# FFN 1 opened by input columns instead of token rows, in one decoder layer on one core

**Profiler page.** How to read it: one execution, slowest core, us unless ns; L and a number is a source line. 1 busy time by engine, 2 the same in 40 slices (tenths; PEclk the granted TensorE clock), 3 DMA queues, 4 the chain that set the end, 5 groups by cost and what they waited for, 6 DMA issues and landing times. The chain is left out here.

```text
span 2366.5 us, 29312 instructions
## 1 busy us (share of the span) xinstructions
PE 2208.2 (93%) x10707; PEld 1840.8 (78%) x10707; DVE 1526.2 (64%) x2163; ACT 965.3 (41%) x1882; POOL 797.5 (34%) x650
## 2 busy tenths in 40 slices
PE   8999999999997999799998899896999999999993
PEld 7788888878785888688886888685788888877782
DVE  6777777656666414687887577736754455468667
ACT  3433333222225112877876466514533333322222
POOL 2466655454440000133211000003244444454443
PEclk9999999999997999799998999998999999999997
DMA  6254445464440410300000000312122222264442
GB/s 253 90 187 161 160 161 171 153 201 151 141 135 27 140 47 28 100 1 1 1 1 1 1 1 1 112 40 107 63 84 92 92 81 80 89 217 135 146 142 107
DMA packets 169123, 230.86 MB, mean 98 GB/s; under 512 B 15696, under 2 KB 114064, under 8 KB 168983
## 3 DMA queue, kind: packets, MB, share of 16 engines
q1 hardware_dynamic: 160920, 199.65, 25.4%
q0 software_dynamic: 8064, 29.36, 3.6%
HBM read 193.32 MB, written 35.66 MB: 97 GB/s over the span
## 5 line engine op out<-in xcount | busy, mean ns | idle before, releaser
L642 POOL TENSOR_TENSOR ffn_raw_u<-ffn_raw_u,ffn_gate 128x1024 f32<-128x1024 f32 x44 | 117.6, 2673 | 148.7 <-DMA ffn_raw_u<-in_ffn_wd 148.7
L642 POOL TENSOR_TENSOR ffn_raw_g<-ffn_raw_g,ffn_gate 128x1024 f32<-128x1024 f32 x44 | 112.0, 2545 | 111.8 <-DMA ffn_raw_g<-in_ffn_wd 106.1
L682 PE MATMUL ffn_banks<-ffn2B_wd_hi,ffn2B_h_hi 128*128 128x512 f32 x352 | 139.1, 395 | 7.7 <-DVE ffn2B_h_lo L662 7.1
L682 PE MATMUL ffn_banks<-ffn1B_wd_hi,ffn1B_h_hi 128*128 128x512 f32 x352 | 138.8, 394 | 2.8 <-DVE ffn1B_h_lo L662 2.8
L682 PE MATMUL ffn_banks<-ffn1B_wd_lo,ffn1B_h_hi 128*128 128x512 f32 x352 | 137.7, 391 | 0.0
L682 PE MATMUL ffn_banks<-ffn1B_wd_hi,ffn1B_h_lo 128*128 128x512 f32 x352 | 137.6, 391 | 0.0
L682 PE MATMUL ffn_banks<-ffn2B_wd_hi,ffn2B_h_lo 128*128 128x512 f32 x352 | 137.3, 390 | 0.0
L682 PE MATMUL ffn_banks<-ffn2B_wd_lo,ffn2B_h_hi 128*128 128x512 f32 x352 | 137.1, 389 | 0.0
L594 DVE TENSOR_TENSOR ffn2A_u<-ffn2A_u,ffn_banks 128x512 f32<-128x512 f32 x64 | 43.9, 686 | 128.1 <-PE ffn_banks L560 121.6
L2149 ACT ACTIVATE nsaa_exps<-nsaa_scores,nsaa_neg_max 128x64 f32<-128x64 f32 (+8 forms) x192 | 107.9, 576 | 16.1 <-DVE nsaa_neg_max L2180 15.6
L963 DVE SCALAR_TENSOR_TENSOR late_part_late<-ada_rows,far_silu_c,late_part_late 128x1024 f32<-128x1024 f32 x56 | 103.6, 1850 | 14.8 <-DMA ada_rows<-in_w_ada 14.8
(11 more groups left out here) (400 smaller groups left out, 6719.4 us busy)
## 6 DMA issues: line engine op xcount, KB each, us to landing
ada_rows<-in_w_ada POOLq DMA_DIRECT2D x56, 512.0 KB, 4.7
ffn_raw_g<-in_ffn_wg SPq DMA_DIRECT2D x44, 512.0 KB, 3.7
ffn_raw_u<-in_ffn_wu SPq DMA_DIRECT2D x44, 512.0 KB, 5.1
ffn_raw_g<-in_ffn_wd SPq DMA_DIRECT2D x44, 512.0 KB, 3.6
ffn_h_raw<-hidden SPq DMA_DIRECT2D x88, 256.0 KB, 3.6
ffn_raw_u<-in_ffn_wd SPq DMA_DIRECT2D x44, 512.0 KB, 3.6
early_w<-in_w_ada SPq DMA_DIRECT2D x16, 512.0 KB, 7.3
mix_in_w_raw<-in_w_in SPq DMA_DIRECT2D x32, 247.0 KB, 2.6
```

Of the source, the lines that this page charges most:

```text
L642: pool.tensor_tensor(self.wd(n), self.wd(n), self.gate[:, :], ALU.mult).then_inc(self.gated, 1)
L682: last = pe.matmul(self.banks[:, at, :], h[m][:, i * P:(i + 1) * P], w[m][:, e * HALF:(e + 1) * HALF], start=(f == 0 and p == 0), stop=(f ...
```

**Starting point.**

- median of 3 runs: 2368.81 us (2366.44 to 2371.56)
- the profiled execution: its time, its span: 2368.27 us, 2366.5 us
- TensorE (PE) busy: 2208.2 us, 93% of the span
- VectorE (DVE) busy: 1526.2 us, 64%
- ScalarE (ACT) busy: 965.3 us, 41%
- GpSimd (POOL) busy: 797.5 us, 34%
- first slice of the span (59 us): DMA: 253 GB/s

**Task.**

```python
mod = jax.nn.silu(c) @ w_ada[l] + b_ada[l]
sh1, sc1, g1, sh2, sc2, g2, sh3, sc3, g3 = jnp.split(mod[:, None, :], N_MOD, axis=-1)
u = x * (1.0 + sc1) + sh1
x = layer_norm(ALPHA * x + 0.5 * (1.0 + g1) * swiglu(u, ffn1_wg[l], ffn1_wu[l], ffn1_wd[l]), ln_g[l, 0], ln_b[l, 0])
# swiglu(u, wg, wu, wd) = (silu(u @ wg) * (u @ wu)) @ wd
# x is 1024 x 1024, wg and wu are 1024 x 2816, w_ada is 1024 x 9216, all float32
```

**Change tried.** For FFN 1 the quarters are turned in the order (0, 2, 1, 3): input columns 0 to 511 of all tokens first, then columns 512 to 1023. The loads of `w_ada` and of x, the scale sums, the shift sums and the modulation are each cut into two halves by input columns. Four products that need only the first half (b11 and t3, for f = 0 and 1) come before the turns of the second half, with the second half's sums between them. The second half's turns use four banks instead of six. The blends lie in the memory in another order. FFN 2 keeps the order by rows.

```diff
+class ByColumns:
+    lineup = ("b11", "t3", "b21", "t1", "t2", "t4", "b22")
+    opening = tuple((int(x[0]), x[2:]) for x in ("0 b11", "0 t3", "1 b11", "1 t3", "0 b21", "1 b21", "0 t1", "0 t2", "1 t1", "0 t4",
+                                                 "1 t2", "0 b22", "1 t4", "1 b22"))
+    quarters = (0, 2, 1, 3)
+    temps = ("t3", "t1", "t2", "t4")
+    late_banks = (1, 5, 3, 7)
...
-            for name in ("a22", "s4", "a11", "s2", "s1", "a12", "s3"):
+            for name in ("a22", "s4", "s2", "s1", "a11", "s3", "a12"):
...
     def _(sp):
...
-        for k in range(DC):
-            for v in range(EARLY):
-                sp.dma_start(early_w[:, v, k, :], w_src[:, k, v * D:(v + 1) * D]).then_inc(w_in[v][k], 16)
-            if k == 3:
-                ffn.load(sp, 0)
...
+        for h in range(2):
+            for k in range(DC):
+                for v in range(EARLY):
+                    sp.dma_start(early_w[:, h, v, k, :],
+                                 w_src[:, k, v * D + h * HALF:v * D + (h + 1) * HALF]).then_inc(w_in[h][k], 16)
+                if k == 3 and h == 0:
+                    ffn.load(sp, 0)
+                if k == 1 and h == 1:
+                    ffn.load_next(sp, 0)
+            for t in range(2):
+                tiles, cols_of = slice(4 * t, 4 * t + 4), slice(h * HALF, (h + 1) * HALF)
+                sp.dma_start(x_early[:, tiles, cols_of], x_src[:, tiles, cols_of]).then_inc(x_in[2 * h + t], 16)
...
     def _(act):
...
-        opening_act(ffn, act, uf, scale, shift)
+        for k in range(2 * KC):
+            ffn.place(act, uf, k, scale, shift)
+        for k in range(KC):
+            ffn.round_blend(act, uf, "s3", k)
+        ffn.keep_p1(act, 0)
+        ffn.round_weight(act, 1, "b11")
+        ffn.round_weight(act, 1, "t3")
+        ffn.keep_p1(act, 1)
+        act.wait_ge(modulated, 4)
+        for k in range(KC):
+            ffn.place(act, uf, 2 * KC + k, scale, shift)
+            ffn.round_blend(act, uf, "a12", k)
+        for k in range(KC):
+            ffn.place(act, uf, 3 * KC + k, scale, shift)
+        ffn.round_weight(act, 1, "b21")
+        for k in range(KC):
+            ffn.round_blend(act, uf, "s1", k)
...
     def _(dve):
...
+        for k in range(DC):
+            weigh_early(0, k)
+        modulate(0)
+        for w in ffn.plan.lineup:
+            ffn.split_first(dve, w)
+        for k in range(KC):
+            ffn.round_blend_here(dve, uf, "a11", k)
+            ffn.split_blend(dve, uf, "a11", k)
+        for k in range(KC):
+            ffn.make_s3(dve, uf, k)
+        for k in range(KC):
+            ffn.split_blend(dve, uf, "s3", k)
+        for k in range(DC):
+            weigh_early(1, k)
...
+        modulate(1)
+        for k in range(KC):
+            ffn.split_blend(dve, uf, "a12", k)
+        for k in range(KC):
+            ffn.make_s1(dve, uf, k)
+            if k == 1:
+                ffn.split_weight(dve, 1, "b21")
+        for k in range(KC):
+            ffn.split_blend(dve, uf, "s1", k)
+            ffn.make_s2(dve, uf, k)
+        for k in range(KC):
+            ffn.split_blend(dve, uf, "s2", k)
+        for k in range(KC):
+            ffn.split_blend(dve, uf, "a22", k)
+        for n in range(2):
+            ffn.mix(dve, 0, n)
+        ffn.split_weight(dve, 1, "t1")
...
     def _(pe):
...
-        for m in range(4 * KC):
-            if m == 2 * KC:
-                ffn.product(pe, 0, "b11")
...
+        open_scale(0)
         for k in range(DC):
+            sum_scale(0, k)
...
+        sum_shift(0)
+        for m in range(2 * KC):
             if m % KC == 0:
                 pe.wait_ge(x_in[m // KC], 16)
             ffn.turn(pe, x_early, uf, m)
-        for f, w in OPENING[1:]:
+        ffn.product(pe, 0, "b11")
+        pe.wait_ge(ffn.placed, 2 * KC)
+        open_scale(1)
+        for k in range(2):
+            sum_scale(1, k)
+        ffn.product(pe, 0, "t3")
+        for k in range(2, 6):
+            sum_scale(1, k)
+        ffn.product(pe, 1, "b11")
+        ffn.product(pe, 1, "t3")
+        for k in range(6, DC):
+            sum_scale(1, k)
+        sum_shift(1)
+        for m in range(2 * KC, 4 * KC):
+            if m % KC == 0:
+                pe.wait_ge(x_in[m // KC], 16)
+            if m == 2 * KC:
+                pe.wait_ge(modulated, 4)
+            ffn.turn(pe, x_early, uf, m)
+        for f, w in ffn.plan.opening[4:]:
             ffn.product(pe, f, w)
```

More of the change, by code:

```diff
@@ L322, with bank, placed_by @@
 TURN_BANKS = (5, 6, 7, 1, 2, 3)
[L325 to L335, removed]
+class ByRows:
+    lineup = OPEN
+    opening = OPENING
+    quarters = (0, 1, 2, 3)
+    temps = ("t1", "t2", "t3", "t4")
+    free = {1: 4 * KC, 2: 4 * KC, 3: 4 * KC}
+    def bank(self, m):
+        return TURN_BANKS[m % len(TURN_BANKS)]
+    def placed_by(self, m):
+        return max(0, m - len(TURN_BANKS) + 1)
+class ByColumns:
[5 more added lines that the diff above has]
+    late_banks = (1, 5, 3, 7)
+    free = {1: 4 * KC, 2: 2 * KC, 3: 4 * KC}
+    def bank(self, m):
+        if m < 2 * KC:
+            return TURN_BANKS[m % len(TURN_BANKS)]
+        return self.late_banks[m % len(self.late_banks)]
+    def placed_by(self, m):
+        if m < 2 * KC:
+            return max(0, m - len(TURN_BANKS) + 1)
+        return max(2 * KC, m - len(self.late_banks) + 1)
 def mixed_no(f, n):
@@ L342, with __init__ @@
 class SplitFfn:
-    def __init__(self, nc, s, stage, wg, wu, wd, h_dram, ident):
-        self.nc, self.h_dram, self.ident = nc, h_dram, ident
+    def __init__(self, nc, s, stage, wg, wu, wd, h_dram, ident, plan):
+        self.nc, self.h_dram, self.ident, self.plan = nc, h_dram, ident, plan
         self.src = {"g": wg[0].rearrange("(c p) n -> p c n", p=P), "u": wu[0].rearrange("(c p) n -> p c n", p=P)}
@@ L399, in __init__, with weight_no, product_no, temps_of @@
         self.rows_in, self.grown = s.sem("rows_in"), s.sem("grown")
+    def weight_no(self, f, w):
+        return (self.plan.lineup if f < 2 else WEIGHTS).index(w)
+    def product_no(self, f, weight):
+        if f < 2:
+            return self.plan.opening.index((f, weight)) + 1
+        return len(PRODUCTS) * f + [p[1] for p in PRODUCTS].index(weight) + 1
+    def temps_of(self, f):
+        return self.plan.temps if f < 2 else ("t1", "t2", "t3", "t4")
     def block_of(self, weight):
@@ L439, in mix_weights @@
             pool.wait_ge(self.split, 7 * (f - 1))
-        for n, (out, a, b) in enumerate((("t1", "b12", "b11"), ("t2", "b22", "t1"), ("t3", "b22", "b12"), ("t4", "b21", "t2"))):
-            if n in (1, 3):
-                pool.wait_ge(self.t_made, 4 * f + n)
+        made_of = {"t1": ("b12", "b11"), "t2": ("b22", "t1"), "t3": ("b22", "b12"), "t4": ("b21", "t2")}
+        for n, out in enumerate(self.temps_of(f)):
+            a, b = made_of[out]
+            if b[0] == "t":
+                pool.wait_ge(self.t_made, 4 * f + self.temps_of(f).index(b) + 1)
             pool.tensor_tensor(self.block_of(out), self.block_of(a), self.block_of(b), ALU.subtract).then_inc(self.t_made, 1)
@@ L447, in round_weight @@
         if w[0] == "t":
-            act.wait_ge(self.t_made, 4 * f + int(w[1]))
+            act.wait_ge(self.t_made, 4 * f + self.temps_of(f).index(w) + 1)
         if f:
-            act.wait_ge(self.made, product_no(f - 1, w))
+            act.wait_ge(self.made, self.product_no(f - 1, w))
         act.activation(self.b_hi[w][:, :], self.block_of(w), ACT.Copy).then_inc(self.rounded, 1)
     def split_first(self, eng, w):
-        eng.wait_ge(self.rounded, weight_no(0, w) + 1)
+        eng.wait_ge(self.rounded, self.weight_no(0, w) + 1)
         eng.tensor_tensor(self.b_lo[w][:, :], self.block_of(w), self.b_hi[w][:, :].bitcast(F32),
@@ L459, in split_weight @@
     def split_weight(self, dve, f, w):
-        dve.wait_ge(self.rounded, 7 * f + weight_no(f, w) + 1)
+        dve.wait_ge(self.rounded, 7 * f + self.weight_no(f, w) + 1)
         dve.tensor_tensor(self.b_lo[w][:, :], self.block_of(w), self.b_hi[w][:, :].bitcast(F32),
@@ L467, in turn @@
     def turn(self, pe, x, uf, m):
[L469 to L473, removed]
+        at, k = divmod(m, KC)
+        t, d = divmod(self.plan.quarters[at], 2)
+        if self.plan.placed_by(m):
+            pe.wait_ge(self.placed, self.plan.placed_by(m))
         for i in range(4):
-            last = pe.transpose(self.banks[:, TURN_BANKS[m % ring], i * P:(i + 1) * P],
+            last = pe.transpose(self.banks[:, self.plan.bank(m), i * P:(i + 1) * P],
                                 x[:, 4 * t + i, (d * KC + k) * P:(d * KC + k + 1) * P], self.ident[:, :])
@@ L479, in place @@
     def place(self, act, uf, m, scale, shift):
-        blk, k = divmod(m, KC)
+        at, k = divmod(m, KC)
+        blk = self.plan.quarters[at]
         c = blk % 2 * KC + k
         act.wait_ge(self.turned, m + 1)
```

(135 more changed lines are left out.)

12 lines of the change are left out of this document (3 added, 9 removed).

**After the run.** The kernel now needs 0.72% more time.

The changed kernel takes 2386.03 us (median of 5 runs, 2382.47 to 2389.37) against 2368.81 us: ratio 1.0072, 95% interval 1.0057 to 1.0087. It is slower by 17 us. The forecast was 2378 us, between 2366 and 2385 us.

What follows compares the result with a forecast made beforehand. TensorE was taken to bound the opening; 7.8 us for products, some 2 us for rounding and banks, about 1 us of gaps, less 1.3 us, delay it 9.5 us: 2368.8 + 9.5 = 2378.3 us, range 2366 to 2385 us.

Steps and rivals of the forecast that it cites:

- no matmul goes and that only gaps can close: In the opening: the same 128 small matmuls, turns and 14 products remain; gaps of 2.4, 2.0 and 1.7 us could close.
- the last placing off by 9.5 us: The second half's last placing, at 58.1 us before, was to come 9.5 us later, near 67.6 us.
- 7.8 us for three more products ahead of it: Before the last eight turns: four products instead of one, which puts the last placing off by 7.8 us.
- The price of 2.6 us a product: TensorE's products: 12 matmuls each, at 10 us for 46 matmuls, so 2.6 us a product.
- The 1.3 us less at the start: Gap before the first sum: about 1.3 us shorter, since the first pair of loads is half as large.
- VectorE's chain: From last placing to start of the last two products: about 39 VectorE operations of some 0.6 us; 27.6 us before.
- about 1 us of new gaps ahead of the placing: TensorE gets about 1 us more of gaps, as VectorE has seven weight splits ahead of a11, then s3.
- the forecast's other side: Opening: early products keep TensorE busy, later blends in time; 1.3 + 2.0 + 1.7 us of gaps go, 2363.8 us; faster by over 0.2%: 0.11.

**Why the prediction had the sign and not the size.**

The main cause of the 17 us: the new order of the queues makes TensorE wait for VectorE, with work that it can't pass, and its clock falls behind these waits. Between the first sum and the first product of f = 2, TensorE idles 15.6 us instead of 6.7 us and is busy 85.7 us instead of 78.8 us for the same matmuls. Some 10 us of the 17 us by ratio, 7 to 9 us by the trace, come from the order of the queues behind the second half's turns: with only that order changed the ratio fell from 1.0072 to 1.0031. The rest comes mostly from the stretch between the two halves.

- The forecast said that no matmul goes and that only gaps can close. This held. TensorE was busy with sums all the time before, and with the loads and sums halved but all of them first, and everything else by rows, the kernel took 2370.62 us at a ratio of 1.0000.
- The forecast put the last placing off by 9.5 us, of which 7.8 us for three more products ahead of it. It came 10.25 us later, and that this is so near is luck in part. The three products took 12.5 us and the first of them waited 3.5 us, while the sums of scale and shift took 25.4 us instead of 31.0 us. (The price of 2.6 us a product was read from 46 matmuls in a row of 10 us, which also counts those that reach over its edges; the last two products took 5.56 us before, 2.8 us each.) The 1.3 us less at the start did not come: TensorE waited 0.56 us instead of 2.39 us for its first loads, but then 0.92 and 1.79 us for later ones.
- The forecast let the end follow the last placing by the length of VectorE's chain, 27.6 us from the last placing to the start of the last two products. This is the step that failed. That distance was 30.3 us in the changed kernel, 25.8 us with only the order of the queues behind the placing changed, and 32.1 us with three products moved behind the turns as well. With the three products moved alone, the last placing came 7.8 us earlier and f = 2 only 4.7 us. With the tail's order changed alone the placing hardly moved (67.2 us instead of 68.4 us), yet f = 2 came 8.6 us earlier, and the ratio fell from 1.0072 to 1.0031. When the three products were moved on top of that, the placing came 6.6 us earlier and nothing was won (1.0036 against 1.0031). In the end a kernel whose last placing came 3.1 us earlier than before still started f = 2 1.4 us later. The 27.6 us were no chain of VectorE alone: in the kernel before TensorE's own products filled 24.6 us of that time without a gap, and with three of them already done before the turns there were fewer to fill it.
- In the forecast's own terms the loss goes so: 10.25 us for the placing, 2.7 us for the longer distance behind it, 2.8 us for the last two products (8.37 us instead of 5.56 us, at a granted clock of 0.50), and 1.4 us of the 17.2 us behind f = 2.
- The forecast named about 1 us of new gaps ahead of the placing and left those behind it to the chain. The traces showed 8.9 us in all, for other reasons. In the tail, b22 of f = 0 had gone behind t2 of f = 1, so that three sums and a split of VectorE's stood between it and t4 of f = 1 (a wait of 3.0 us instead of 1.7 us); and the split of t1 for f = 1 stood behind four splits and two sums (3.1 us, where the kernel before had none). Between the halves, VectorE made s3 while GpSimd mixed the weights of f = 1, whose load now came earlier: two subtractions took 3.44 us and two splits 3.43 us, where the same kinds took 1.28 us for two with GpSimd idle. TensorE waited 3.5 us for s3. The same slowing stood in the kernel before at another place: beside GpSimd's mixing, from 39.8 to 45.6 us, splits of a11 took 1.65 us instead of 0.69 us, and TensorE waited 2.0 us in the first product. That wait went, as the forecast's other side had it, and a longer one came. The Trainium skill, "SBUF — State Buffer", section "Who interferes with whom", says that a VectorE instruction with two inputs in SBUF contends with a GpSimd instruction that reads SBUF; the traces agree, 0.69 us against about 1.7 us.
- The forecast had no term for the clock; it put at nothing, without a reason, what the slower matmuls cost. The granted clock fell to 0.50 in or behind each of the three waits, once during the sums and once during the second half's turns, and the matmuls behind the waits took 0.43 us from start to start instead of 0.23 us. The products took 49.8 us of TensorE's time instead of 39.9 us and the turns 11.8 us instead of 8.8 us; the sums, of which a part now ran at the higher level, gave 5.6 us back. With 36 matmuls put into the three waits, the clock behind them stayed at 1.00 and f = 2 came 4.6 us earlier, though by time (1.0059, interval 1.0043 to 1.0076) this is not told apart from the changed kernel. The Trainium skill, "TensorE: Matmul & The Clock Gate", section "What's actually happening", says that the array's clock is gated to the lower level by default and that activity releases it; this trace agrees, at 0.50 behind waits and 1.00 in dense products.
- The forecast's other side, in which the early products keep TensorE busy throughout, failed at the same place: a product that waits holds back the work behind it. In the changed kernel 48 sums of the second half stood behind the product that waited 3.5 us for s3; with the three products moved behind the turns and the tail in the other order, the second half's 64 sums ran without a gap from 34.2 us on.

The middle is shown less sharply than the tail: with the weights of f = 1 loaded last and the second half's sums taken ahead of s3 (with three products behind and the tail changed), f = 2 came 5.6 us earlier, and the ratio went from 1.0036 (1.0023 to 1.0049) to 1.0015 (1.0004 to 1.0027). These intervals overlap a little, and the two moves were made together and not told apart. At the end 3.6 us (0.9 to 6.4 us) are left, of which the trace places 1.4 us in the opening.

**What to carry to other kernels.**

Where one engine's work is fixed and only its order changes, count its idle time and its clock over the whole stretch; here the time of a milestone, the last input's placing, was no measure, as work done ahead of it was missing behind it. After a reorder, walk the in-order queue of the bounding engine and ask for each entry which other engine's queue it waits for and what stands ahead there: two entries at the wrong place cost this kernel 7 to 10 us. Price a wait of three microseconds on TensorE at more than its length, since here the matmuls behind it ran at half the clock for 3.4 to 5.9 us.

**What the runs showed of the hardware.**

In these traces TensorE's clock fell in the midst of runs of small sums (each loads a block of weights and streams one column). In the run with the weights of f = 1 loaded last and the second half's sums ahead of s3, 64 of them ran without a gap from 34.25 us; two of its windows, with the fall between them:

```profile
34.00:38.50 4.50, 4.50 (x43) 4.46 (x41) 3.98 (x6) 0.00 (x0) 0.00 (x0) 1.00 1.05 409
39.50:43.50 4.00, 4.00 (x20) 4.00 (x21) 4.00 (x8) 3.22 (x6) 0.00 (x0) 0.50 1.07 305
```

A row also counts a sum or two that reach over its edges, so one sum took about 0.11 us at the upper level and 0.21 us at the lower. In the kernel before, the 128 sums for the scale take 27.47 us, 0.21 us each, the pace of the lower level, though the rows of that stretch show a granted clock of 1.00.

The turns show which is right. The same kind of turn, in one run without a gap, changes its pace in the midst; the first two rows are the kernel before, the last two the changed kernel, each for the turns alone (busy time and instructions of PE and PEld, clock, DMA share, GB/s):

```profile
38.40:41.30 2.90, 2.90 (x14) 2.90 (x15) 1.00 1.07 373
41.40:43.20 1.80, 1.80 (x18) 1.80 (x18) 1.00 0.18 39
...
27.00:29.40 2.40, 2.40 (x13) 2.40 (x12) 1.00 0.02 4
29.50:30.30 0.80, 0.80 (x9) 0.80 (x7) 1.00 0.23 65
```

The pace doubles at 41.4 us in the one and at about 29.6 us in the other; the slower pace stands with transfers beside it (DMA share 1.07) and without (0.02). The trace's first record of the clock, which says 1.00, begins at these times. So the 1.00 shown ahead of them stands for no record, and the pace tells the level: the lower one. The kernel before runs all its sums at it. In the changed kernel the clock rises 12 us sooner, and of the second half's sums a part goes at half the price; that is the gain in this order that its waits used up.
